# Delta rule of a decoder layer: log-decay rows of chunks 2 and 3 through DRAM, and turned queries times the exponential of the rows

**Trace summary.** One profiled execution on the slowest core, in us unless ns is written; L12 is line 12 of the kernel. 1 busy time (PEld: TensorE's weight loads), 2 busy tenths in 40 slices (PEclk: granted clock), 3 DMA queues, 4 the chain that ended last, 5 costly groups with the idle time before them and its releaser, 6 DMA issues.

```text
span 958.9 us, 21255 instructions
## 1 busy us (share of the span) xinstructions
PE 931.3 (97%) x8658; PEld 877.0 (91%) x8658; DVE 514.8 (54%) x716; ACT 400.1 (42%) x694; POOL 237.0 (25%) x140
## 2 busy tenths in 40 slices
PE   6999999999997998999999999999999999999997
PEld 6999999998986776678899999999999999999997
DVE  5237598988887644332256657743443344334444
ACT  7435545556753455422222334422442145124433
POOL 2006975667779002000000004570000000000000
PEclk9999999999997999999999999999999999999999
DMA  8666696676686388679634942323333332253312
GB/s 251 175 229 209 206 305 191 194 221 194 202 261 195 100 253 275 217 239 294 198 89 133 284 119 82 107 79 102 89 88 89 98 98 88 88 150 113 94 37 89
DMA packets 184173, 156.50 MB, mean 163 GB/s; under 512 B 9217, under 2 KB 146123, under 8 KB 183702
## 3 DMA queue, kind: packets, MB, share of 16 engines
q1 hardware_dynamic: 165126, 141.33, 48.0%
q10 hardware_dynamic: 18968, 14.07, 4.8%
HBM read 146.51 MB, written 8.95 MB: 162 GB/s over the span
## 4 chain that ended last, share of the span: by engine, by line
PE 89%; DVE 4%; ACT 2%; POOL 2%; DMA 1%; issue 1%; SPq 1%; ACTq 0%; DVEq 0%
PE ps L462 72%; PE ps L2152 3%; PE ps L2161 3%; PE ps L2004 2%; PE ps L1823 2%; POOL ring L775 1%; PE ps L1971 1%; PE ps L2174 1%; PE ps L1994 1%; PE ps L2228 1%; DMA w_raw<-in_w_in 1%; PE ps L2181 1%; DVE lg L1277 1%; PE ps L1861 1%; DVE w_low L451 1%
## 5 line engine op out<-in xcount | busy, mean ns | idle before, releaser
L462 PE MATMUL ps<-xh,w_high 128*128 128x256 f32 x1216 | 256.8, 292 | 1.3 <-DVE w_low L451 0.9
L462 PE MATMUL ps<-xl,w_high 128*128 128x256 f32 x1216 | 245.4, 283 | 0.0
L462 PE MATMUL ps<-xh,w_low 128*128 128x256 f32 x1216 | 245.2, 283 | 0.0
L451 DVE TENSOR_TENSOR w_low<-w_raw,w_high 128x1024 fp32r<-128x1024 f32 x123 | 161.4, 1312 | 149.9 <-ACT w_high L446 149.6
L446 ACT ACTIVATE w_high<-w_raw 128x1024 fp32r<-128x1024 f32 x124 | 131.2, 1058 | 260.2 <-PE ps L462 258.8
L462 PEld LDWEIGHTS ps<-xh,w_high 128*128 128x128 f32 x1216 | 187.8, 189 | 17.9 <-issue 13.0
L462 PEld LDWEIGHTS ps<-xh,w_low 128*128 128x128 f32 x1216 | 189.1, 189 | 0.0
L462 PEld LDWEIGHTS ps<-xl,w_high 128*128 128x128 f32 x1216 | 189.0, 189 | 0.0
L775 POOL TENSOR_TENSOR ring<-ring,qb 128x1024 f32<-128x1024 f32 x64 | 153.0, 2414 | 109.0 <-DVE mtqk L1292 52.1
L462 PE MATMUL ps<-ml,w_high 128*128 128x256 f32 (+1 forms) x640 | 128.9, 283 | 0.0
L462 PE MATMUL ps<-mh,w_low 128*128 128x256 f32 (+1 forms) x640 | 128.9, 283 | 0.0
(11 more groups left out here) (378 smaller groups left out, 1117.6 us busy)
## 6 DMA issues: line engine op xcount, KB each, us to landing
ring<-in_cache_k SPq DMA_DIRECT2D x128, 256.0 KB, 3.2
ring<-in_cache_v SPq DMA_DIRECT2D x128, 256.0 KB, 3.5
w_raw<-in_w_in SPq DMA_DIRECT2D x66, 256.0 KB, 4.1
w_raw<-in_w_up SPq DMA_DIRECT2D x64, 256.0 KB, 3.1
w_raw<-in_w_down SPq DMA_DIRECT2D x64, 256.0 KB, 2.9
w_raw<-in_w_in ACTq DMA_DIRECT2D x24, 256.0 KB, 4.3
w_raw<-in_w_out SPq DMA_DIRECT2D x16, 256.0 KB, 3.3
ht_dram<-ht ACTq DMA_DIRECT2D x1, 2080.0 KB, 15.0
```

Of the source, the lines that this page charges most:

```text
L451: dve.tensor_tensor(w_low[:, u % 2], w_raw[:, u % 4], w_high[:, u % 2].bitcast(F32), ALU.subtract).then_inc(S_lo, 1)
L462: last = pe.matmul(out[:, a:b], w[:, u % 2, k, :], x[:, i, a:b], start=(first + i == 0 and w is w_high and x is rhs_h), stop=(first + i == ...
```

**Starting point.**

| | before |
|---|---|
| time, median of 3 (lowest, highest) | 959.33 us (958.87, 960.33) |
| profiled execution: span | 958.9 us |
| busy: PE / VectorE / ScalarE / GpSimd | 97% / 54% / 42% / 25% |
| chain that ended last, share of PE | 89% |

**Reference program.**

```python
def gated_delta_chunked(q, k, v, g, beta, s0):
    ...
    gc = jnp.cumsum(chunks(g), axis=-1)                       # log decays, summed along a chunk
    decay = jnp.exp(jnp.where(causal, gc[..., :, None] - gc[..., None, :], -jnp.inf))
    a = jnp.where(strict, jnp.einsum('bhnid,bhnjd->bhnij', kb, kc) * decay, 0.0)
    ...
    qk = jnp.where(causal, jnp.einsum('bhnid,bhnjd->bhnij', qc, kc) * decay, 0.0)

    def step(state, xs):
        qi, ki, ui, wi, gi, qki = xs
        v_new = ui - wi @ state
        o = (qi * jnp.exp(gi)[..., None]) @ state + qki @ v_new
        g_last = gi[..., -1:]
        state = state * jnp.exp(g_last)[..., None] + jnp.einsum(
            'bhcd,bhce->bhde', ki * jnp.exp(g_last - gi)[..., None], v_new)
        return state, o
```

**Modification.** All four chunks: the queries scaled by the exponential of the log decays are no longer made and transposed. ScalarE takes the exponential of the spread rows into `qgt`, and VectorE multiplies the transposed queries, still in bank X, by it (`qg_ready`). Chunks 2 and 3: the rows are not spread by TensorE; one more small product ahead of the delta rule writes them once, they go to DRAM, and a broadcast DMA, issued by ScalarE two chunks ahead, brings them to all partitions of `qgt`.

```diff
 # SyncE, in the attention
+                if n == 4:
+                    sp.wait_ge(*done("gr_out"))
+                    sp.dma_start(gr_dram, gr[:]).then_inc(gr_kept, 16)
 # ScalarE
             def decays(c):
...
-                act.wait_ge(S["gb_sums"], c + 1)
-                if c >= 2:
+                if c < 2:
+                    act.wait_ge(S["gb_sums"], c + 1)
+                    rows = X
+                else:
+                    act.wait_ge(gr_landed, 16 * (c - 1))
                     act.wait_ge(S["ona_l_out"], c - 1)
-                A(glx[:, c, 0:HA], X[:, :, P - 1], ACT.Exp).then_inc(S["dec_in"], 1)
+                    rows = qgt[:, p]
                 for h in range(HA):
-                    last = A(An[:, p, h], X[:, h], ACT.Abs, scale=-1.0, bias=gc[:, c, h:h + 1])
+                    last = A(An[:, p, h], rows[:, h], ACT.Abs, scale=-1.0, bias=gc[:, c, h:h + 1])
                 last.then_inc(S["dec_in"], 1)
-                act.wait_ge(S["dec_in"], 2 * c + 2)
+                act.wait_ge(S["dec_in"], 3 * c + 1)
+                A(qgt[:, p], rows, ACT.Exp).then_inc(S["dec_in"], 1)
+                act.wait_ge(S["dec_in"], 3 * c + 2)
+                A(glx[:, c, 0:HA], qgt[:, p, :, P - 1], ACT.Copy).then_inc(S["dec_in"], 1)
                 A(An[:, p], An[:, p], ACT.Exp, scale=-1.0).then_inc(S["dec_n"], 1)
...
-                if c < 2:
-                    act.wait_ge(S["q_scaled"], c + 1)
-                    for h in range(HA):
-                        last = A(sq_[p][:, h], tm[:, c, h * DA:(h + 1) * DA], ACT.Copy, scale=egc[:, c, h:h + 1])
-                    last.then_inc(S["qg_scaled"], 1)
...
-                    act.wait_ge(S["qg_turned"], c + 1)
-                    A(qgt[:, p], X, ACT.Copy).then_inc(S["qgt_out"], 1)
...
                     act.wait_ge(S["o_sums"], c + 1)
+                    if c < 2:
+                        act.wait_ge(gr_kept, 16)
+                        act.dma_start(qgt[:, p].rearrange("p h t -> p (h t)"),
+                                      bc(gr_dram[HA * (c + 2):HA * (c + 3)].rearrange("(o h) t -> o (h t)", o=1), [P, HA * P]))\
+                            .then_inc(gr_landed, 16)
 # VectorE
-                if stage == "decays" and c >= 2:
-
-                    v.wait_ge(S["q_scaled"], c + 1)
-                    TT(sq_[p][:], q, wide(egc[:, c]), ALU.mult).then_inc(S["qg_scaled"], 1)
-                elif stage == "products":
+                if stage == "products":
+                    v.wait_ge(S["dec_in"], 3 * c + 2)
+                    v.wait_ge(S["qt_out"], c + 1)
+                    TT(qgt[:, p], X, qgt[:, p], ALU.mult).then_inc(S["qg_ready"], 1)
                     v.wait_ge(S["kt_out"], c + 1)
 # TensorE
+                mm(bank(7, 2 * P, NCH * HA)[:, P:2 * P], steps, cf[:, K_TRI:K_TRI + P], start=True, stop=True,
+                   skip_group_check=True).then_inc(*did("gc_sums"))
...
                 if stage == "sums":
-                    if c >= 2:
-                        pe.wait_ge(S["s_out"], c - 1)
...
-                    heads(X, [(lambda h: bc(gg[:, c, h:h + 1], [P, P]), lambda h: cf[:, K_TRI:K_TRI + P])])\
-                        .then_inc(S["gb_sums"], 1)
+                    if c < 2:
+                        heads(X, [(lambda h: bc(gg[:, c, h:h + 1], [P, P]), lambda h: cf[:, K_TRI:K_TRI + P])])\
+                            .then_inc(S["gb_sums"], 1)
                 elif stage == "turn":
                     pe.wait_ge(S["q_scaled"], c + 1)
-                    pe.wait_ge(S["dec_in"], 2 * c + 2)
+                    if c < 2:
+                        pe.wait_ge(S["dec_in"], 3 * c + 2)
+                    else:
+                        pe.wait_ge(S["s_out"], c - 1)
...
                     heads(Y, [(lambda h: Em[:, p, h], lambda h: Em[:, p, h])]).then_inc(S["kk_sums"], 1)
+                    pe.wait_ge(S["qg_ready"], c + 1)
                     heads(X, [(lambda h: Em[:, p, h], lambda h: Dm[:, p, h])]).then_inc(S["qk_sums"], 1)
                 elif stage == "start":
                     pe.wait_ge(S["d_ready"], c + 1)
                     turn_heads(Y, [Dm[:, p, h] for h in range(HA)]).then_inc(S["e_turned"], 1)
-                    pe.wait_ge(S["qg_scaled"], c + 1)
-                    pe.wait_ge(S["qkt_ready"], c + 1)
-                    turn_heads(X, [sq_[p][:, h] for h in range(HA)]).then_inc(S["qg_turned"], 1)
                 elif stage.startswith("left"):
                     if lv == 1:
                         pe.wait_ge(S["e_out"], c + 1)
-                        pe.wait_ge(S["qgt_out"], c + 1)
+                        pe.wait_ge(S["qkt_ready"], c + 1)
```

More of the change, by code:

```diff
@@ L206, in hybrid_step @@
     qb_dram = nc.dram_tensor("qb_dram", [NS, WB], F32, kind="Internal").ap()
+    gr_dram = nc.dram_tensor("gr_dram", [NCH * HA, P], F32, kind="Internal").ap()
     xp, xs = x_prompt[0], x_sample.rearrange("b s d -> (b s) d")
@@ L321, in hybrid_step @@
         scr = at("scr", [3 * NS, CC], F32, r1 + 70144)
+        gr = at("gr", [NCH * HA, P], F32, r1 + 82208)
         rtmp = at("rtmp", [P, 2, SEQ], F32, r1 + 28672)
@@ L347, in hybrid_step @@
         ys = at("ys", [NS, DM], F32, r1 + 61568)
-        assert r1 + 82208 <= 229376, r1 + 82208
+        assert r1 + 82720 <= 229376, r1 + 82720
         ps = ctx.enter_context(nc.psum_tensor("ps", [P, 8 * 512], F32))
@@ L368, in hybrid_step @@
         (c_landed, x_landed0, x_landed1, x_landed2, x_landed3, x_landed4, pt_landed, st_landed, stored, stored_kv,
-         stored_cs, ht_kept, ht_landed, id_landed, wr_landed, qb_kept, qb_landed, qb_rest) = [sem(n) for n in (
+         stored_cs, ht_kept, ht_landed, id_landed, wr_landed, qb_kept, qb_landed, qb_rest, gr_kept, gr_landed) = [sem(n) for n in (
             "c_landed", "x_landed0", "x_landed1", "x_landed2", "x_landed3", "x_landed4", "pt_landed", "st_landed",
-            "stored", "stored_kv", "stored_cs", "ht_kept", "ht_landed", "id_landed", "wr_landed", "qb_kept", "qb_landed", "qb_rest")]
+            "stored", "stored_kv", "stored_cs", "ht_kept", "ht_landed", "id_landed", "wr_landed", "qb_kept", "qb_landed", "qb_rest", "gr_kept", "gr_landed")]
         x_landed = [x_landed0, x_landed1, x_landed2, x_landed3, x_landed4]
@@ L380, in hybrid_step @@
             pt_out att_pv onb_h_out onb_l_out sel_turned pv_done sq_out sq_red gb_sums
-            dec_in dec_n dec_t gl_out q_scaled qg_scaled k_scaled k_ready q_turned qt_out qg_turned
-            qgt_out ktr_turned kt_out kk_sums an_ready qk_sums qkt_ready eye_in d_ready e_turned e_out lv_q0 lv_q1 lv_q_out0 lv_q_out1
+            dec_in dec_n dec_t gl_out q_scaled qg_ready k_scaled k_ready q_turned qt_out
+            ktr_turned kt_out kk_sums an_ready qk_sums qkt_ready eye_in d_ready e_turned e_out lv_q0 lv_q1 lv_q_out0 lv_q_out1
             lv_e0 lv_e1 lv_e_out0 lv_e_out1 lv_d0 lv_d1 lv_d_out0 lv_d_out1 wt_sums wt_out vn_sums vn_new o_sums s_sums s_out osq_out on_ms on_root
@@ L390, in hybrid_step @@
         once = {
-            "vector": """fw_out scr_out masks_out rope_q ba_out sp_in gate_ready gc_out own_out z_out0 z_out1
+            "vector": """fw_out scr_out masks_out rope_q ba_out sp_in gate_ready gc_out gr_out own_out z_out0 z_out1
                 z_out2 z_out3 sm_kq sm_bc sm_dlt sm_oms sel_red bias_ready lg_biased row_sums den_out
@@ L794, in _ @@
                     g.wait_ge(S["q_turned"], c + 1)
-                    g.wait_ge(S["qg_scaled"], c + 1)
                     g.wait_ge(S["k_scaled"], c + 1)
@@ L1350, in _ @@
                     v.tensor_copy(gc[:].rearrange("p c h -> p (c h)"), bank(7, NCH * HA)).then_inc(*did("gc_out"))
+                    v.tensor_copy(gr[:], bank(7, 2 * P, NCH * HA)[:, P:2 * P]).then_inc(*did("gr_out"))
                 if u == 6:
@@ L1891, in sum_gates @@
                 pe.wait_ge(*done("gate_ready"))
-                mm(bank(7, NCH * HA), cf[:, K_TRI:K_TRI + P], gg[:, 0:NCH].rearrange("p c h -> p (c h)"), start=True,
-                   stop=True).then_inc(*did("gc_sums"))
+                steps = gg[:, 0:NCH].rearrange("p c h -> p (c h)")
+                mm(bank(7, NCH * HA), cf[:, K_TRI:K_TRI + P], steps, start=True, stop=True, skip_group_check=True)
+                mm(bank(7, 2 * P, NCH * HA)[:, P:2 * P], steps, cf[:, K_TRI:K_TRI + P], start=True, stop=True,
+                   skip_group_check=True).then_inc(*did("gc_sums"))
             def turn_moba_heads(n):
                 if n == 4:
-                    pe.wait_ge(*done("gc_out"))
+                    pe.wait_ge(*done("gr_out"))
                 if n == 0:
@@ L2193, in _ @@
                 if stage == "sums":
-                    if c >= 2:
-                        pe.wait_ge(S["s_out"], c - 1)
-                    elif c == 0:
+                    if c == 0:
                         pe.wait_ge(S["gate_out"], 1)
```

**Effect.** Change in run time: +0.37%.

| | before | after |
|---|---|---|
| time, median of 20 (lowest, highest) | 959.99 us (958.46, 961.26) | 963.25 us (959.93, 967.17) |
| ratio to before, 95% interval | | 1.0037 (1.0027 to 1.0046) |
| profiled execution: span | 958.9 us | 960.0 us |
| busy: PE / VectorE / ScalarE / GpSimd | 97% / 54% / 42% / 25% | 97% / 54% / 42% / 25% |

A forecast was written before the change was run, and what follows sets the result against it. The prediction took TensorE to bound the kernel, its order of work deciding in the delta rule. Its sum was 959.3 - 2.2 + 0.3 + 2.5 + 0.4 = 960.3 us, range 957.5 to 963.5.

The forecast's parts named there:

- the hold in chunk 1: Chunk 1, queries by keys: TensorE waits for VectorE's multiplication from 288.0 to about 295.2; about 2.5 us lost, less removed transposes.
- chunk 0's hold: Chunk 0, queries by keys: TensorE held from 267.94 to about 270.2, mostly swallowed by chunk 1's wait; say 0.4 us lost.
- The gain from chunk 2 on: Delta rule from chunk 2: TensorE work removed, 0.97 + 0.8 + 0.45, about 2.2 us gained.
- the spread of chunk 2's rows: Chunk 2: TensorE no longer spreads the rows over the partitions; 0.97 us gained.
- the copy in chunk 2: Chunk 2: ScalarE's copy into qgt, part of a 1.09 us TensorE wait, goes; say 0.8 us gained.
- chunk 3's transposes: Chunk 3: the transposes of scaled queries on TensorE go; about 0.45 us gained, by estimate.
- the extra small product: Ahead of the delta rule: one more small TensorE product to write the rows of chunks 2 and 3; about 0.3 us lost.
- The way to slower that the prediction named: Chunk 1's hold of about 7 us lowers the clock earlier, chunk 0's delay adds in full: 963 us; slower had 0.35.

**Why the kernel became slower, and where the prediction went wrong.**

**The cause.** The change puts a wait into TensorE's list: queries by keys may start only when VectorE has multiplied the transposed queries. In chunks 0 and 1 VectorE is still busy with the cached keys and the sample there, so TensorE stood 2.09 and 7.14 us in the profiled execution. A wait at the same place and of nearly the same length (8.4 us in the two chunks), put into the kernel before with nothing else changed, took 962.88 us against 959.98, a ratio of 1.0032 (1.0020 to 1.0044); the change itself measured 1.0037 (1.0027 to 1.0046). With the change kept out of chunks 0 and 1 the ratio was 1.0004 (0.9993 to 1.0015) and, on another chip, 1.0008 (0.9998 to 1.0018). So the wait is enough for the whole loss, the loss sits in chunks 0 and 1, and the rest of the change gives nothing back. Taking the wait off TensorE's list confirms this less cleanly, as ScalarE had to wait in its place: 1.0033 and 1.0017 in two measurements, and 1.0001 and 1.0011 with the rows of chunks 2 and 3 also spread by TensorE again. Why the first of these was as slow as the change stays open.

**Where VectorE would hold TensorE: right.** The prediction had the hold in chunk 1 end at about 295.2 us, and the transposes behind it begin near 301; they were 295.75 and 301.65. In chunk 0 it had 270.2; it was 270.12.

**What the holds cost: near.** Predicted 2.5 for chunk 1 and 0.4 for chunk 0, 2.9 us together, with the scaled transposes that fall away there already taken off. The wait alone cost 2.9 us, but in a kernel that still has these transposes, so that the same figure is partly luck. Like for like is the change against the change kept out of chunks 0 and 1, on one chip: 2.6 us between the medians (963.40 and 960.79), 1.8 by the ratios. The split was not measured. That chunk 0's hold is mostly swallowed is so in the first profile: of 2.09 us, 0.45 was left where TensorE came to the products of chunk 1 (287.56 instead of 287.11), with chunk 0's scaled transposes gone. In a second profile of the changed kernel that hold was 4.25 us, and VectorE came to chunk 1 4.1 us later. The times of the change also scatter more, 959.93 to 967.17 against 958.46 to 961.26 us. Whether the wait makes such delays more frequent wasn't tried.

**The gain from chunk 2 on: the step that failed.** The prediction counted 0.97 us for the spread of chunk 2's rows, 0.8 for the copy in chunk 2 and 0.45 for chunk 3's transposes, 2.2 in all, against 0.3 for the extra small product, so 1.9 us net. The small product, for which it had no row, cost 0.4: work behind it began 0.54 us after the product ahead of it, and 0.14 before. The change for chunks 2 and 3 alone gained nothing that can be measured; its two medians lie 0.7 us over before. This, and not the hold, turned the forecast of no change into a measured loss: without the 2.2 us, and from the median of 20 executions, 959.99, instead of 959.3, the same sum gives 963.2 us, and 963.25 was measured.

**Where that gain went, as far as the traces show it.** Against the kernel before, TensorE was 0.68 us late ahead of chunk 2's old spread, and the profile gives each term from there on.

- Chunk 2's spread, counted at 0.97, brought 0.08 (0.60 late at 361.39). A round of cached values beside it took 1.91 us instead of 1.10, and weight loads waited 0.6 us in it for cached values to land. The DMA of chunk 2's rows, 256 KB with 4.5 us to landing, was issued at 340.30, 7 us ahead of that round. In the six profiles of kernels that bring the rows by DMA this round took 1.28 to 2.09 us, and one of the next five, behind the DMA of chunk 3's rows, 1.21 to 1.86; in the five profiles of kernels without it this round took 1.10 to 1.61 and the next five at most 1.10 each. So the DMA seems to hold the cached values up; but they were late at other places without it too, and it was not tried alone.
- Chunk 2's copy, counted at 0.8, brought 0.47, with 0.11 more for a longer round taken off (0.13 late at 373.83). The work that left TensorE there stood before a wait for ScalarE. With it gone the wait grew from 1.09 to 1.84 us, for the copy of the transposed matrix instead of the copy of the scaled queries.
- Right after this wait the granted clock fell, which was not counted: the next round of cached values took 2.37 us instead of 1.09, and by 378.48 TensorE was 1.52 late, 1.39 more. Weight loads also waited 0.2 us for cached values in that round, so not all of it need be the clock.
- Chunk 3's transposes, counted at 0.45, brought 0.43 (1.09 late at 384.67).

The stretches below (width; busy us of each engine with instructions; granted clock; DMA share; GB/s) show the clock as a share of 2.4 GHz, the mean of its two levels, 1.2 and 2.4 GHz. Before:

```profile
374.00:386.00 12.00, 10.22 (x243) 6.79 (x229) 5.48 (x10) 6.91 (x17) 4.31 (x4) 1.00 0.73 233
```

The change:

```profile
374.00:386.00 12.00, 10.77 (x187) 6.54 (x179) 6.22 (x12) 6.62 (x15) 4.32 (x4) 0.86 0.81 258
```

The change for chunks 2 and 3 alone, in its second run:

```profile
374.00:386.00 12.00, 10.20 (x184) 6.74 (x184) 6.77 (x12) 7.10 (x17) 4.32 (x4) 0.86 0.86 270
```

All six profiles of kernels that bring the rows by DMA have a stretch between 374 and 400 us with a clock of 0.86 to 0.88; in the five profiles of kernels where TensorE spreads them it is 1.00 there throughout. In four of the six it fell right behind the wait for ScalarE, in two some 14 us later. That the spread itself keeps the clock up was not tried by putting it back as idle work. Nor does it settle the balance in time: with the wait in chunks 0 and 1 in place and the rows spread by TensorE again, the kernel was nearly as slow as the change (1.0031), and with that wait out of the way rows by DMA and rows by TensorE lay within 0.06% on one chip.

**The way to slower that the prediction named** was a lower clock in chunk 1 with chunk 0's delay added in full, 963 us. The size came out, but in the first profile not by that cause: in 292 to 306 us the clock was 0.76, higher than before, 0.63. The clock's loss came 75 us later, where the prediction had booked a gain. In the second, longer profile the clock did fall earlier, to 0.58 in 273 to 277 us right behind chunk 0's hold of 4.25 us (1.00 in the first profile); but in 258 to 292 us it was 0.95 there and also in three of the four profiles of kernels that multiply the transposed queries without the wait, so the hold is not shown to be its cause.

**What to carry to other kernels.**

A wait between two engines that both work through fixed lists costs what the slower list is behind at that place; read it off the two start times in the old trace before moving work onto the other engine. Work that leaves TensorE ahead of a wait is little gain: here it turned in good part into a longer wait, and a lower clock behind it took back more than was saved in that profile. That the shorter work brought the lower clock was seen each time, but not tried alone. Rows that come by DMA instead of by TensorE are not free where TensorE's operands stream in as well: count what their arrival may lose, and measure it. To price a wait, put it alone into the old kernel: that took two lines here and gave the cleanest number of the study.

**What the runs showed of the hardware.**

In the longer profile of the change, a VectorE product of 32 columns took 2.34 us where it took 0.19 in the first. It ended together with a GpSimd product on the cached keys, at 272.0 us, which had begun 0.05 us before it (GpSimd's timeline of that execution):

```profile
269.64 2.34 POOL L780 TENSOR_TENSOR ring<-ring,qb 128x1024 f32<-128x1024 f32 x1 [0.25 <-DMA ring<-in_cache_k]
```

In the first profile of the change the GpSimd product began at 270.04, after VectorE's of 269.27, and VectorE's took 0.19. So shifts of 0.4 us in each engine's start changed their order, and with it over 2 us. The Trainium skill, SBUF — State Buffer, section "SBUF: two separate sides", says that VectorE instructions with two SBUF inputs and GpSimd instructions that read SBUF take a shared port pair as an exclusive lock for the whole instruction, whichever starts first; both instructions here have two inputs in SBUF, and these rows agree.
